# The low-rank gate product among the near keys, on raw fp32 activations in column tiles, in a hybrid attention and gated linear attention block

### What is the reference?

```python
h = rmsnorm(x, norm1_g[layer])                  # x * rsqrt(mean(x^2) + eps) * g
proj = h @ w_in[layer]
aq, ak, av, gq, gk, gv, gr, glr, ga, gb = jnp.split(proj, IN_SPLIT_POINTS, axis=-1)
...                                             # glr: 16 columns (GLA_GATE_RANK)
log_a = jax.nn.log_sigmoid((glr @ w_gate_lr[layer] + b_gate[layer]).astype(jnp.float32))
log_a = (log_a / GLA_GATE_NORMALIZER).reshape(B, S, GLA_HEADS, GLA_KEY_DIM)
```

### Which lines change?

The eight slabs are rounded in one pass: ACT reads the raw activations, multiplies by the gain and writes `ht_hi`; the raw activations stay as they are. The subtract goes from POOL to DVE, as one scalar_tensor_tensor (raw times gain minus hi, `split_all`), placed by hand between DVE's other work.

The low-rank product takes the raw fp32 activations and fp32 weights that DVE has multiplied by the gain (two products, `glr_w`). Four column tiles of 32 columns (the 16 weight columns twice) each sum two of the eight slabs, into four blocks of 32 partitions of banks 1 and 2: 16 products after slab 3 of k0. DVE copies the sums out (`glr_full`), multiplies them by `rstd_b`, and after slab 7 two fp32 products with a 128x128 matrix `fold` add the four parts and spread them to the 128 rows that the gate logits want, into banks 0 and 1. ACT and DVE round and split from there. `fold` is made on DVE from the identity (a reduction and two small scalings).

Other moves: the turned queries, turned probabilities and `second_output` each come a slab later, `spread_rstd` a slab earlier; on ACT the copy `o_2` comes before the root, softplus of head 0 no longer waits for `k_ready`, and the last unit of v0 is rounded after it; POOL's loads of `rope0`, `mask0` and the gate weights wait for `glr_done`; the gate logits of head 0 come before slab 1 of v0; `rot0` and `glr_w` lie elsewhere in SBUF.

```diff
-            for c in range(KC):
-
-                pool.wait_ge(ht_rounded, c + 1)
...
-                pool.tensor_tensor(ht_lo[:, c, :], xt_raw[:, c, :], ht_hi[:, c, :].bitcast(F32), ALU.subtract)\
-                    .then_inc(ht_ready, 1)
-
             pool.wait_ge(q_roped, 3)
             pool.dma_start(glr_raw[:, :, :], wglr).then_inc(glr_loaded, 16)
 
             pool.wait_ge(ht_ready, KC)
+            pool.wait_ge(glr_done, 1)
             pool.dma_start(rope0[:, :, :], c_rope0).then_inc(near_loaded, 16)
...
+            def low_rank():
+
+                pe.wait_ge(turned_copied, 2)
+                pe.wait_ge(glr_weighted, 2)
+                for k in range(KC):
+                    pe.wait_ge(xt_loaded[k], 16)
+                for h in range(2):
+                    for k in range(2):
+                        for part in range(4):
+                            c = 4 * k + part
+                            mm = pe.matmul(ps[part * 32:(part + 1) * 32, 1 + h, :],
+                                           glr_w[:, c, :, :].rearrange("p a r -> p (a r)"),
+                                           xt_raw[:, c, h * HALF:(h + 1) * HALF], start=(k == 0), stop=(k == 1))
+                mm.then_inc(glr_done, 1)
+
+            def fold_low_rank():
+
+                pe.wait_ge(o_copied, 2)
+                pe.wait_ge(glr_scaled, 1)
+                for half in range(2):
+                    mm = pe.matmul(bank(half), fold[:, :], glr_full[:, half * HALF:(half + 1) * HALF], start=True, stop=True)
+                mm.then_inc(glr_folded, 1)
+
             def spread_rstd():
 
                 pe.wait_ge(diag_ready, 1)
+                pe.wait_ge(glr_copied, 1)
...
-                 features_ready=ht_ready, after={0: turn_last_queries, 1: second_probs, 3: second_output, 7: spread_rstd})
+                 features_ready=ht_ready, after={1: turn_last_queries, 2: second_probs, 3: low_rank, 4: second_output, 6: spread_rstd,
+                        7: fold_low_rank})
             pe.wait_ge(o_copied, 2)
-            pe.wait_ge(glr_split, 1)
-            for h in range(2):
...
-                for k in range(KC):
-                    for x in (ht_lo, ht_hi):
-                        mm = pe.matmul(bank(h), glr_w[:, k, :, :, :].rearrange("p a b r -> p (a b r)"),
-                                       x[:, k, h * HALF:(h + 1) * HALF],
-                                       start=(k == 0 and x is ht_lo), stop=(k == KC - 1 and x is ht_hi))
-            mm.then_inc(glr_done, 1)
...
-                   {3: lambda: gate_logits(0), 5: near_scores, 7: turn_near_probs})
+                   {1: lambda: gate_logits(0), 5: near_scores, 7: turn_near_probs})
...
-                act.activation(xt_raw[:, c, :], xt_raw[:, c, :], ACT.Copy, scale=gain1[:, c:c + 1]).then_inc(ht_gained, 1)
-                act.wait_ge(ht_gained, c + 1)
-                act.activation(ht_hi[:, c, :], xt_raw[:, c, :], ACT.Copy).then_inc(ht_rounded, 1)
+                act.activation(ht_hi[:, c, :], xt_raw[:, c, :], ACT.Copy, scale=gain1[:, c:c + 1]).then_inc(ht_rounded, 1)
...
+            def split_all(c):
+
+                dve.wait_ge(ht_rounded, c + 1)
+                if c == KC // 2:
+                    dve.wait_ge(multiplied, LAST_BORROWER + 1)
+                dve.scalar_tensor_tensor(ht_lo[:, c, :], xt_raw[:, c, :], gain1[:, c:c + 1], ht_hi[:, c, :].bitcast(F32),
+                                         ALU.mult, ALU.subtract).then_inc(ht_ready, 1)
+
...
             ahead("v2")
+            split_all(0)
             ahead("q0")
+            split_all(1)
 
             mask_scores(2, 2, residue_scores(1), p12, mask12[:, 1, :], 2 * HEADS)
             rotate_queries(0, 3)
+            split_all(2)
+            split_all(3)
+            dve.wait_ge(glr_loaded, 16)
+            for a in range(2):
+                dve.tensor_tensor(glr_w[:, :, a, :], glr_raw[:, :, :], each(gain1, KC, RANK), ALU.mult)\
+                    .then_inc(glr_weighted, 1)
             split_until(LAST["k0"] + 2)
+            for c in range(4, KC):
+                split_all(c)
+            dve.wait_ge(glr_done, 1)
+            dve.wait_ge(ht_ready, KC)
+            dve.tensor_copy(glr_full[:, :], banks(1, 2)).then_inc(glr_copied, 1)
             dve.wait_ge(root, 1)
...
+            dve.wait_ge(rstd_ready_b, 1)
+            dve.wait_ge(glr_copied, 1)
+            dve.tensor_tensor(glr_full[:, :], glr_full[:, :], rstd_b[:, :], ALU.mult).then_inc(glr_scaled, 1)
+            split_gate(0)
             dve.wait_ge(near_loaded, 32)
-            dve.wait_ge(rstd_ready_b, 1)
...
-            rotate_keys("k0", 3, 3, k0, NEAR, rstd_b[:, NEAR0:S], rope0, rot0, scale_low_rank, split_low_rank)
+            rotate_keys("k0", 3, 3, k0, NEAR, rstd_b[:, NEAR0:S], rope0, rot0, after_read=split_low_rank)
```

More of the change, by code:

```diff
@@ L351, in block_program @@
         ht_rounded, ht_ready = sem("ht_rounded"), sem("ht_ready")
-        ht_gained = sem("ht_gained")
         squared, root, rstd_ready, diag_ready, rows_done, rstd_ready_b = (
@@ L363, in block_program @@
             sem(n) for n in ("below_ready", "lift_ready", "attn_ready", "attn_turned", "attn_rounded", "attn_split"))
-        glr_rounded, glr_split, glr_done, glr_scaled, glr_hi_ready, glr_ready = (
-            sem(n) for n in ("glr_rounded", "glr_split", "glr_done", "glr_scaled", "glr_hi_ready", "glr_ready"))
+        glr_weighted, glr_done, glr_copied, glr_scaled, glr_folded, glr_hi_ready, glr_ready = (
+            sem(n) for n in ("glr_weighted", "glr_done", "glr_copied", "glr_scaled", "glr_folded", "glr_hi_ready",
+                             "glr_ready"))
         gate_rounded, gate_split = sem("gate_rounded"), sem("gate_split")
@@ L484, in load_gate @@
                     .then_inc(gate_loaded, 16)
-            pool.wait_ge(glr_split, 1)
+            pool.wait_ge(glr_done, 1)
             load_gate(0)
@@ L1137, in _ @@
                 square_row(t)
+            act.wait_ge(pv_done, 2)
+            act.activation(o_2[:, :, :], bank(0).rearrange("p (h n) -> p h n", h=HEADS), ACT.Copy).then_inc(o_copied, 1)
             act.wait_ge(squared, KC)
             root_of(rstd_tok, ss_tok, root)
-            act.wait_ge(pv_done, 2)
-            act.activation(o_2[:, :, :], bank(0).rearrange("p (h n) -> p h n", h=HEADS), ACT.Copy).then_inc(o_copied, 1)
             def round_gate(h):
@@ L1191, in _ @@
             act.wait_ge(neg_bias_ready, 1)
-            act.wait_ge(k_ready, 3)
             soft_gate(0)
+            round_until(LAST["v0"])
             round_gate(1)
@@ L1374, in rotate_keys @@
                 dve.tensor_tensor(kt[:, :, :], src, over(per_token, HEADS, width), ALU.mult).then_inc(k_read, 1)
+                if after_read is not None:
+                    after_read()
                 dve.wait_ge(k_read, n)
@@ L1441, in _ @@
             dve.tensor_tensor(rstd_sq, rstd_tok, rstd_tok, ALU.mult)
-            dve.wait_ge(glr_rounded, 1)
-            dve.tensor_tensor(glr_w[:, :, :, 1, :], glr_raw[:, :, :].rearrange("p k (a r) -> p k a r", a=1)
-                              .to_broadcast([P, KC, 4, RANK]), glr_w[:, :, :, 0, :].bitcast(F32), ALU.subtract)\
-                .then_inc(glr_split, 1)
+            link(dve.tensor_reduce(fold[:, 0:RANK], ident[:, :].rearrange("p (g c) -> p c g", g=4)[:, 0:RANK, :], AX.X,
+                                   ALU.add))
+            follow()
+            link(dve.tensor_scalar(fold[:, RANK:P].rearrange("p (a c) -> p a c", a=7), over(fold[:, 0:RANK], 7, RANK),
+                                   0.5, None, ALU.mult))
+            follow()
+            dve.tensor_scalar(fold[:, 0:RANK], fold[:, 0:RANK], 0.5, None, ALU.mult)
             ahead("k0")
```

30 lines of the change are left out of this document (11 added, 19 removed).

### What does the profiler show before the change?

The page is one execution under the profiler, slowest core; times in us unless marked ns, Lnnn a source line. Parts: engine busy times, 40 slices in busy tenths (PEclk is TensorE's granted clock), DMA queues, the critical chain, the costliest instruction groups (busy, mean ns, idle before and its releaser), DMA issues.

```text
span 463.4 us, 5789 instructions; the slowest of 8 cores (451.7 to 463.4 us)
## 1 busy us (share of the span) xinstructions
PE 427.4 (92%) x2244; PEld 358.8 (77%) x2244; DVE 329.0 (71%) x435; ACT 294.1 (63%) x412; POOL 39.4 (8%) x44
## 2 busy tenths in 40 slices
PE   0979999799999999999996969999999999999994
PEld 0958998689977778888885858888867678888882
DVE  1669668971059596888459755565699999989974
ACT  3574677968920487384458554364867788687773
POOL 1100003503600000210012000000000000000000
PEclk9989999999999999999999988999999999999999
DMA  7999949956621120211098799869799899999961
GB/s 214 279 349 339 309 141 325 289 198 220 182 66 52 45 98 3 74 47 45 1 269 279 233 303 336 268 207 337 241 314 328 298 324 333 335 345 320 325 246 45
DMA packets 29371, 103.81 MB, mean 224 GB/s; under 512 B 3616, under 2 KB 3744, under 8 KB 29344
## 3 DMA queue, kind: packets, MB, share of 16 engines
q1 hardware_dynamic: 27504, 97.66, 64.3%
q10 hardware_dynamic: 1152, 4.19, 2.8%
q0 software_dynamic: 688, 1.58, 1.1%
HBM read 102.90 MB, written 0.52 MB: 223 GB/s over the span
## 4 chain that ended last, share of the span: by engine, by line
PE 64%; DVE 21%; DMA 7%; ACT 4%; SPq 2%; issue 1%; DVEq 0%; ACTq 0%
PE ps L593 17%; DVE wlo L1340 12%; DMA raw<-wstream 7%; PE ps L547 7%; PE ps L549 7%; PE ps L548 6%; PE ps L885 6%; PE ps L898 3%; PE ps L570 2%; PE ps L572 2%; PE ps L571 2%; PE ps L974 2%; PE ps L976 2%; PE ps L975 2%; ACT whi L1007 2%; PE ps L604 1%
## 5 line engine op out<-in xcount | busy, mean ns | idle before, releaser
L1340 DVE TENSOR_TENSOR wlo<-raw,whi 128x1024 fp32r<-128x1024 f32 x170 | 206.2, 1257 | 45.8 <-ACT whi L1007 45.3
L1007 ACT ACTIVATE whi<-raw 128x1024 fp32r<-128x1024 f32 x170 | 170.3, 1056 | 31.9 <-DMA raw<-wstream 29.8
L547 PE MATMUL ps<-wlo,h_hi 128*128 128x512 f32 x168 | 67.4, 401 | 10.3 <-DVE wlo L1340 10.3
L549 PE MATMUL ps<-whi,h_lo 128*128 128x512 f32 x168 | 66.1, 394 | 0.0
L548 PE MATMUL ps<-whi,h_hi 128*128 128x512 f32 x168 | 66.0, 393 | 0.0
L547 PEld LDWEIGHTS ps<-wlo,h_hi 128*128 128x128 f32 x168 | 31.8, 189 | 19.3 <-DVE wlo L1340 12.6
L549 PEld LDWEIGHTS ps<-whi,h_lo 128*128 128x128 f32 x168 | 31.8, 189 | 6.9
L593 PE MATMUL ps<-ht_lo,whi 128*128 128x512 f32 (+3 forms) x128 | 37.0, 370 | 0.0
L548 PEld LDWEIGHTS ps<-whi,h_hi 128*128 128x128 f32 x168 | 31.9, 190 | 5.9
L593 PE MATMUL ps<-ht_hi,whi 128*128 128x512 f32 (+3 forms) x128 | 35.3, 357 | 0.0
L593 PE MATMUL ps<-ht_hi,wlo 128*128 128x512 f32 (+3 forms) x128 | 35.2, 356 | 0.0
(11 more groups left out here) (255 smaller groups left out, 790.4 us busy)
## 6 DMA issues: line engine op xcount, KB each, us to landing
raw<-wstream SPq DMA_DIRECT2D x162, 512.0 KB, 7.1
xt_raw<-xt SPq DMA_DIRECT2D x8, 512.0 KB, 10.3
x_all<-xtok ACTq DMA_DIRECT2D x8, 512.0 KB, 4.4
raw<-xblk SPq DMA_DIRECT2D x8, 512.0 KB, 5.8
x_raw<-x3t SPq DMA_DIRECT2D x4, 256.0 KB, 8.4
x_sub<-xtok SPq DMA_DIRECT2D x2, 512.0 KB, 16.5
x<-xtok SPq DMA_DIRECT2D x1, 512.0 KB, 11.1
gain_sb<-gain SPq DMA_DIRECT2D x1, 512.0 KB, 12.9
```

Source lines behind the costliest of these rows:

```text
L547: pe.matmul(dst, x_hi[:, k, :], w_lo[:, kk, :], start=first, stop=False)
L549: mm = pe.matmul(dst, x_lo[:, k, :], w_hi[:, kk, :], start=False, stop=last)
L1007: act.activation(whi[SLOT[u]][:, :], raw[SLOT[u]][:, :], ACT.Copy).then_inc(rounded, 1)
L1340: dve.tensor_tensor(wlo[s][:, :], raw[s][:, :], whi[s][:, :].bitcast(F32), ALU.subtract)\
```

### What were the times without the change?

| | |
|---|---|
| median of 3 runs | 476.98 us (463.9 to 478.48) |
| profiled execution | 465.47 us |
| its span, slowest core (core 1) | 463.4 us |
| spans of the 8 cores | 451.7 to 463.4 us |
| busy share of the span: PE, DVE, ACT, POOL | 92%, 71%, 63%, 8% |
| bytes read from HBM, mean rate | 102.90 MB, 223 GB/s |

### What was expected?

PE, busy 92% of the span, was taken as the bound. Splits -2.9, the exchange of low-rank products -0.5 and gate logits -0.5 sum to -3.9 us, so 465.47 becomes 461.6 us; range 457.5 to 474.0.

### Did it help?

Run time went down by 0.82%.

| | before | changed |
|---|---|---|
| median of 19 runs each, us | 464.84 | 462.52 |
| lowest run, us | 463.21 | 458.67 |
| profiled execution, us | 465.47 | 462.73 |
| its span, slowest core, us | 463.4 (core 1) | 460.8 (core 0) |
| last product of PE, mean of the 8 cores, us | 451.20 | 448.62 |

The ratio is 0.9918, with a 95% interval of 0.9894 to 0.9943: 3.8 us off 465, between 2.7 and 4.9. The forecast of 461.6 against 465.47 is a ratio of 0.9917. The other runs agree: a second series of the changed kernel, taken with the experiments, gave 0.9889 (0.9800 to 0.9978).

The account below looks back on a forecast made before the run.

Parts of the forecast that it names:

- the likeliest case: The forecast sum of all steps, 461.6 us, chance 0.5, its own range 459.5 to 463.5 us.
- step 1: Ahead of and in k0: ht_lo subtracts move from POOL to DVE at 1.30 us each; gain 2.9 us.
- the sign that the prediction itself gives: Step 1 would be wrong if PE waits for ht_lo at the second or third slab of k0.
- Step 1, the holes in q0: In q0, two PE holes that waited for weight splits close, 2.63 us, as DVE is no longer blocked.
- Step 1, the new wait: At k0's second slab, PE waits 0.2 us for slab 1's split; the queries' 0.52 us hole goes.
- Steps 2, 3, 5 and 6: ACT rounds once, off the chain; 32 low-rank products go, 7.7 us; spread_rstd moves before k0's last slab, 1.73; fold 1.73.
- Step 4: Inside k0, 16 low-rank products in four column tiles run side by side in 3.7 us, bounds 3.4 to 13.8.
- Step 7: Ahead of v0, DVE's key read is no longer hidden; the fold fills 1.7 us, PE idles 1.3.
- k0 to v0 as a whole: PE on core 1 from k0's start at 92.5 us to v0 at 135.3; forecast difference -0.8 us.
- Gate logits: After v0's first slab, their operands are ready in time, so the 0.51 us wait goes: -0.5 us.
- Rival C: The gain isn't kept: DMA at 250 to 275 us takes it back; 465.5 us, chance 0.13.
- Rival D: Without holes, cores at clock 0.95 recover 1.7 us: 459.6, chance 0.15; reverse, lower clock after idle before v0, costs 1.7.

Follow-up runs that it names:

- splits_alone: Kernel before with only the one-pass rounding, the ht_lo subtracts on DVE and turned queries and probabilities a slab later; old low-rank product kept: ratio 0.9994 (0.9968 to 1.0020).
- double_round: Changed kernel with ACT rounding every slab twice, as many passes as before; no ratio, k0 to v0 46.48 us.
- early_slab: Changed kernel with DVE's subtract of slab 1 moved ahead of the split of q0's last weight unit (unit 34): ratio 0.9810 (0.9724 to 0.9897).
- pool_subtract_2: Changed kernel with the ht_lo subtracts back on POOL, low-rank weight load issued before the wait for rounding; no ratio, pv1 to k0 10.8 us on six cores.
- changed_again: Changed kernel, unaltered, run again as control beside the experiments: ratio 0.9889 (0.9800 to 0.9978) to the kernel before.
- early_bank_copy: Changed kernel with slab 1 split earlier, DVE's key read cut by bank, and ACT's copy of turned probabilities ahead of a rounding: ratio 0.9838 (0.9796 to 0.9880).
- tiles_serial: Changed kernel with the low-rank product's column tiles one after another instead of in turn: ratio 1.0061 (1.0041 to 1.0081).

### Why was the prediction right, and where its terms were off?

The ratio came as forecast (0.9917, measured 0.9918), and the likeliest case is the one that happened: the holes of q0 close, the column tiles run side by side, the fold and the key read stand where they were put. That the two ratios agree to the last digit is luck: by the stages 3.05 us of the 3.9 came, and the interval allows 2.7 to 4.9. And step 1 failed by the sign that the prediction itself gives for it, a wait of PE for ht_lo at the second slab. The terms by themselves:

- **Step 1, the holes in q0.** Forecast -2.63, mean of the cores -2.6 (-2.05 in splits_alone, with the scatter told there). The scalar_tensor_tensor takes 1.28 us, forecast 1.30; the Trainium skill's half rate (Vector Engine (DVE) Microarchitecture Reference, section 7), which was weighed there, isn't to be seen at 128x1024 fp32 either.
- **Step 1, the new wait: the term that was mis-sized.** The forecast had slab 1 ready at 96.7 against a need at 96.5, a wait of 0.2 us. It is 0.59 on core 1 and 1.14 on the mean of the eight cores, 2.29 at most. On core 1 the load came about as put: ACT's rounding of the last unit began 11.03 us after pv1 before and 9.97 now, 1.06 us sooner for 0.94, and slab 1 was ready 13.5 us after pv1 (forecast 96.7 - 83.11 = 13.6). PE came sooner than put: k0 started 8.78 us after pv1, where 11.98 - 2.63 is 9.35, as a hole that closes gives back more than its idle time. And core 1 is the good case: over the eight cores slab 1 was ready 13.0 to 15.2 us after pv1, 14.15 on the mean, for a k0 that starts at 8.78 us on six of them. So the queries' hole (0.52 on core 1, 1.2 on the mean before) moved to slab 1 and was not removed, as splits_alone shows by itself: -1.6 us in the stages, and 0.9994.
- **Steps 2, 3, 5 and 6.** The pass that was saved is cover, and double_round puts its price, if it is gone, at 1.5 to 2.0 us. Fold 1.88 us by the timeline, 1.72 for the spread by the chain: as the rows of before.
- **Step 4.** 3.64 us forecast 3.7. It waits 0.4 us for ACT's copy, where 0 was forecast.
- **Step 7.** 1.39 us ahead of v0, forecast 1.3.
- **k0 to v0 as a whole.** 42.8 us forecast for core 1, with 0.2 of it a wait; it is 42.8 in early_slab and pool_subtract_2, which have no wait there, and 43.68 in the changed kernel on core 1. The exchange of products is worth 0.2 us less than forecast, the wait costs the rest.
- **Gate logits.** -0.67 us, forecast -0.5: the hole at 149.57 is not there any more.
- **Rival C.** The ends of the cores moved by 2.6 us on the mean (4.3 in changed_again) for a stage sum of 3.05 (3.6): what is gained here is kept to the end. early_slab's 5.3 us of stage gave 6.3 at the ends. These are single executions; the mean span of the eight cores over all executions that enter the ratios (2 to 22 of a kernel) says the same: against the kernel before -4.1 us in changed_again, -5.8 in early_slab (5.3 by stages), -7.4 in early_bank_copy (6.9), +2.6 in tiles_serial (2.3). Only splits_alone is less, -0.7 for 1.6, as told there.
- **Rival D.** The reverse that the range held, a lower clock after new idle, did happen, on three cores of eight where the kernel before had two, and not at v0, where it was put, but behind the holes at slab 1. As the hole moved and did not go, there was nothing of D's gain to take; early_slab, where it goes, has 1.00 on all eight. The hole of 1.39 us ahead of v0 showed no such loss: the next stage is 17.6 to 17.7 us on every core.

### What carries over to other kernels?

When a hole ahead of an engine is closed, ask whether the load that feeds the next instruction of the same queue comes sooner by as much; where it doesn't, the wait moves one place down, and an instruction that doesn't need that load belongs ahead of it. Here one line of order (early_slab) was worth 2.1 us in the stages, two thirds of the change's own 3.05. A hole that looks small on the core one reads can be twice as long on another and take the clock with it: read the edited stretch on every core.

### What had not been expected of the hardware

- fp32 column tiles taken one tile after another cost 8.86 us for 16 products of 32 columns by 512, not the 13.8 that four times 3.4 would be, as each tile began 1.75 us after the one before; in turn they cost 3.64.
- Holes of 1.65 to 2.29 us in a stretch in which PE was otherwise busy were followed on three cores by a mean granted clock of 0.87 to 0.74 over 13 us, and one of 2.23 us was not, nor one of 2.77 in the kernel before; behind the hole of 1.45 us shown above the products kept their length.
